# RMS norm statistics with a token per row in a hybrid diffusion backbone

**Profile.** One profiled execution on the slowest core, in us unless ns is written; L12 is line 12 of the kernel. 1 busy time (PEld: TensorE's weight loads), 2 busy tenths in 40 slices (PEclk: granted clock), 3 DMA queues, 4 the chain that ended last, 5 costly groups with the idle time before them and its releaser, 6 DMA issues.

```text
span 3998.1 us, 57586 instructions
## 1 busy us (share of the span) xinstructions
PE 3837.8 (96%) x21170; PEld 3352.6 (84%) x21170; DVE 2909.3 (73%) x4491; ACT 1684.9 (42%) x2936; POOL 2281.8 (57%) x1240
## 2 busy tenths in 40 slices
PE   6978899999999999999989989999999999999997
PEld 5756898888888888888869989888888888888886
DVE  3775218899875499999973321889987549999997
ACT  3265323557676432232231131355667642222223
POOL 1101224666666688888842222466666668888884
PEclk8999999999999999999989999999999999999998
DMA  5302324788888899999944312478888889999994
GB/s 202 135 1 80 127 85 138 267 286 300 306 303 310 311 335 324 325 320 332 336 151 174 116 58 85 135 256 280 300 302 301 311 313 341 315 330 316 326 335 162
DMA packets 395800, 972.44 MB, mean 243 GB/s; under 512 B 32048, under 2 KB 221232, under 8 KB 381744
## 3 DMA queue, kind: packets, MB, share of 16 engines
q1 hardware_dynamic: 301664, 630.72, 46.3%
q0 software_dynamic: 92160, 335.59, 22.7%
q10 hardware_dynamic: 1744, 3.21, 0.2%
HBM read 835.37 MB, written 133.96 MB: 242 GB/s over the span
## 4 chain that ended last, share of the span: by engine, by line
PE 56%; issue 27%; POOL 11%; DVE 3%; DMA 1%; ACT 1%; DVEq 0%; ACTq 0%; POOLq 0%
PE PS L775 33%; PE PS L763 15%; PE PS L565 5%; POOL SL L445 4%; POOL ROWS L452 4%; POOL SL L436 3%; PE PS L755 2%; DMA ROWS<-u_exp,EI 1%; DVE ROWS L1268 1%; PE PS L716 1%; DVE OH L1257 1%; DVE PO L1194 0%; DVE TS L1189 0%; ACT SH L996 0%; DVE EQ L1234 0%
## 5 line engine op out<-in xcount | busy, mean ns | idle before, releaser
L445 POOL TENSOR_TENSOR SL<-RW,SH 128x1024 fp32r<-128x1024 f32 x512 | 1335.2, 2608 | 728.9 <-ACT SH L996 714.3
L996 ACT CAST SH<-RW 128x1024 fp32r<-128x1024 f32 x512 | 537.3, 1049 | 1410.6 <-PE PS L775 806.3
L763 PE MATMUL PS<-HH,SH 128*128 128x480 f32 x2048 | 799.6, 390 | 6.3 <-POOL SL L445 5.0
L775 PE MATMUL PS<-WH,SH 128*128 128x480 f32 x2048 | 776.9, 379 | 2.1 <-ACT GE L1002 1.3
L763 PE MATMUL PS<-HH,SL 128*128 128x480 f32 x2048 | 776.0, 379 | 0.0
L763 PE MATMUL PS<-HL,SH 128*128 128x480 f32 x2048 | 775.9, 379 | 0.0
L775 PE MATMUL PS<-WH,SL 128*128 128x480 f32 x2048 | 775.0, 378 | 0.0
L775 PE MATMUL PS<-WL,SH 128*128 128x480 f32 x2048 | 774.9, 378 | 0.0
L436 POOL TENSOR_TENSOR SL<-RW,SH 128x1024 fp32r<-128x1024 f32 x84 | 202.3, 2412 | 818.8 <-ACT SH L820 818.8
L1318 DVE TENSOR_TENSOR WL<-GL,WH 128x480 fp32r<-128x480 f32 x256 | 535.2, 2091 | 19.7 <-ACT WH L1035 16.3
L452 POOL DMA_INDIRECT ROWS<-v_exp,EI x320 | 420.8, 1315 | 59.5 <-issue 44.0
(11 more groups left out here) (171 smaller groups left out, 5260.3 us busy)
## 6 DMA issues: line engine op xcount, KB each, us to landing
RW<-u_blk SPq DMA_DIRECT2D x256, 512.0 KB, 4.6
RW<-v_blk SPq DMA_DIRECT2D x256, 512.0 KB, 6.3
gate_acts<-GE SPq DMA_DIRECT2D x256, 240.0 KB, 3.4
router_weights<-GT SPq DMA_DIRECT2D x60, 1024.0 KB, 4.9
GB<-router_weights SPq DMA_DIRECT2D x32, 1920.0 KB, 14.4
GL<-gate_acts SPq DMA_DIRECT2D x256, 240.0 KB, 5.5
RW<-wstream SPq DMA_DIRECT2D x100, 512.0 KB, 4.5
AW<-wpairs SPq DMA_DIRECT2D x40, 1024.0 KB, 5.1
```

Source lines behind the costliest of these rows:

```text
L445: nc.gpsimd.tensor_tensor(SL[:, r % 2], RW[:, r % RAW], SH[:, r % 2].bitcast(F32), ALU.subtract).then_inc(raw_used, 1)
L763: last = mm(PS[:, n % 2, NG:NS], w[:, n % 2, j], a[:, j, NG:NS], start=(j == 0 and q == 0), stop=(j == DJ - 1 and q == 2))
L775: last = mm(PS[:, dj, NG:NS], w[:, k % 2, dj], a[:, k, NG:NS], start=start, stop=stop)
L996: nc.scalar.copy(SH[:, r % 2], RW[:, r % RAW]).then_inc(hi_done, 1)
```

**Timings so far.**

| what | before |
|---|---|
| median of 3 runs | 4002.82 us |
| lowest, highest | 4002.64, 4007.94 us |
| the profiled execution | 3999.92 us |
| its span in the trace | 3998.1 us |
| TensorE busy | 3837.8 us (96%) |
| VectorE busy | 2909.3 us (73%) |
| ScalarE busy | 1684.9 us (42%) |
| GpSimd busy | 2281.8 us (57%) |
| root of the statistics, 128x640, 5 times | 0.79 us each |
| reciprocal of them, 128x640, 5 times | 4.15 us each |
| scaling of a chunk, 128x640, 40 times | 0.82 us each |
| granted TensorE clock, mean | 0.986 |

**Task.**

```python
def rmsnorm(x, g):
    xf = x.astype(jnp.float32)
    y = xf * lax.rsqrt(jnp.mean(xf * xf, axis=-1, keepdims=True) + EPS)
    return (y * g.astype(jnp.float32)).astype(x.dtype)

def modulate(h, shift, scale):
    return h * (1 + scale) + shift
...
hp = modulate(rmsnorm(xp, norm_mix[i]), sh_m_c, sc_m_c)
hs = modulate(rmsnorm(xs, norm_mix[i]), sh_m_s, sc_m_s)
```

**Patch.** The squares become the stationary operand, 128 tokens at a time, and one column of MEAN the moving one, so that a token's mean square lands on one partition: five columns of PSUM for 640 tokens. Root and reciprocal are taken on 128x5. VectorE then builds five diagonal matrices DG from them, and two products of MEAN with DG, of 512 and of 128 columns, put each token's factor, divided by 1024, on all partitions in PSUM. The scaling reads it from there and multiplies by 1024.

```diff
         def variance(n, j):
             pe.wait_ge(sq_done, NORM_STEPS[n] + j + 1)
             at, sq = at_var(n), squares_of(n, j)
-            last = mm(PSf[:, at:at + NS], MEAN, sq[:, 0:NS], start=(j == 0), stop=(j == DJ - 1))
-            if n not in (2, 4):
-                last = mm(PSf[:, at + NS:at + NT], MEAN, sq[:, NS:NT], start=(j == 0), stop=(j == DJ - 1))
+            tiles = TT - 1 if n in (2, 4) else TT
+            for t in range(tiles):
+                last = mm(PSf[:, at + t:at + t + 1], sq[:, t * P:(t + 1) * P], MEAN[:, 0:1],
+                          start=(j == 0 and t == 0), stop=(j == DJ - 1 and t == TT - 1))
             last.then_inc(var_done, 1)
 
         def variance_prompt(n):
             pe.wait_ge(sq_done, NORM_STEPS[n + 1])
             for j in range(DJ):
-                last = mm(PSf[:, NS:NT], MEAN, H[:, j, NS:NT], start=(j == 0), stop=(j == DJ - 1))
+                last = mm(PSf[:, TT - 1:TT], H[:, j, NS:NT], MEAN[:, 0:1], start=False, stop=(j == DJ - 1))
             last.then_inc(var_done, 1)
+
+        def spread_roots(n):
+            pe.wait_ge(dg_done, n + 1)
+            out = rr_ps(n)
+            mm(out[:, 0:NS], MEAN, DG[:].rearrange("p t q -> p (t q)")[:, 0:NS], start=True, stop=True)
+            mm(out[:, NS:NT], MEAN, DG[:, TT - 1], start=True, stop=True).then_inc(rr_done, 1)
...
         for j in range(DJ):
             variance(0, j)
+        spread_roots(0)
         modulation("ada", 8, N_FIRST)
...
         def root(n):
             act.wait_ge(var_done, NORM_STEPS[n + 1])
-            nc.scalar.activation(RR[:], PSf[:, at_var(n):at_var(n) + NT], ACT.Sqrt, bias=EP[:]).then_inc(rt_done, 1)
+            nc.scalar.activation(SV[:], PSf[:, at_var(n):at_var(n) + TT], ACT.Sqrt, bias=EP[:]).then_inc(rt_done, 1)
...
         def norm(n):
             dve.wait_ge(rt_done, n + 1)
-            v.reciprocal(RR[:], RR[:])
+            v.reciprocal(SV[:], SV[:])
             dve.drain()
+            v.tensor_tensor(DG[:], ID.unsqueeze(1).to_broadcast([P, TT, P]),
+                            SV[:].unsqueeze(2).to_broadcast([P, TT, P]), ALU.mult).then_inc(dg_done, 1)
+            dve.wait_ge(rr_done, n + 1)
 
             def scaled(j):
-                v.tensor_tensor(H[:, j], X[:, j], RR[:], ALU.mult).then_inc(xn_done, 1)
+                v.scalar_tensor_tensor(H[:, j], rr_ps(n), float(D), X[:, j], ALU.mult, ALU.mult).then_inc(xn_done, 1)
```

More of the change, by code:

```diff
@@ L148, in hybrid_step @@
     TW = tiny("TW", 1)
+    SV = tiny("SV", TT)
     assert at_small[0] <= off[0]
@@ L192, in hybrid_step @@
     CC, _ = sb("CC", [P, NT], F32, at=at_CAND)
-    RR, _ = sb("RR", [P, NT], F32, at=at_CAND + 2560)
+    DG, _ = sb("DG", [P, TT, P], F32, at=at_CAND + 2560)
     PS = nc.alloc_psum_tensor("PS", [P, 8, 512], F32)
@@ L214, in hybrid_step, with rr_ps @@
     HTOK_PS = PSf[:, 1024:2048]
+    def rr_ps(n):
+        at = 2048 if n else 1024
+        return PSf[:, at:at + NT]
     IOTA_PS = PSf[:, 2048:2048 + NKEY]
@@ L233, in hybrid_step @@
     aw_in, aw_used = [sem(f"aw_in{k}") for k in range(2)], sem("aw_used")
+    dg_done, rr_done = sem("dg_done"), sem("rr_done")
     sq_done, var_done, rt_done, xn_done = sem("sq_done"), sem("var_done"), sem("rt_done"), sem("xn_done")
@@ L599, in project @@
                 variance(norm, DJ - 1)
+                spread_roots(norm)
         pe.sem_inc(proj_done, 2)
@@ L804, in experts @@
             variance_prompt(2 * l + 2)
+            spread_roots(2 * l + 2)
         experts(0, "pq")
```

**After the run.** The edit cost 0.6% of the run time.

| what | before | after |
|---|---|---|
| median | 4003.06 us (4 runs) | 4029.97 us (4 runs) |
| lowest, highest | 4002.64, 4007.94 us | 4024.69, 4031.20 us |
| ratio, 95% interval | | 1.006 (1.0048 to 1.0072) |
| span of the profiled execution | 3998.1 us | 4029.4 us |
| granted TensorE clock, mean | 0.986 | 0.977 |

The change made the kernel slower by 0.6%. A second series had the changed kernel at 4025.92 us beside 4004.5 us, ratio 1.0052 (1.0037 to 1.0067). The medians of that series include one disturbed run of the kernel before (5128.23 us) and one of a variant (20703.26 us, the one with the spreading moved), which shift them by less than 1 us; the ratios and their intervals leave both out.

What follows compares the result with a forecast made beforehand. The prediction took each norm as a serial chain with nothing else running, its one-column products bound by weight loads at half clock. Terms: +12 +6 +6 -3 = +21 us, less some overlap, gave 4020 us, range 3996 to 4030.

Steps and rivals of the forecast that it cites:

- One-column products don't lift the clock: Statistics of norms 0, 2 and 4: TensorE expected to stay at half clock (0.50), where wide squares' products climbed to 1.00.
- The price of such a product: One-column statistics products, each bound by its weight load: 0.234 us at half clock, 0.117 at full.
- A round of eight: Eight one-column instructions in norms 2 and 4: 1.87 us at half clock or 0.94 at full, against 0.86 for wide ones.
- The chain from the sums to the first scaled tile: End of each norm's sum to first scaled tile: 5.1 us shrinks to 2.7 to 3.8, gaining 1.3 to 2.4 per norm.
- Norms 2 and 4: Norm 2's sums take 15.0 us instead of 9.3, the prompt's 3.7 instead of 2.1, chain 1.3 less: +6 us; norm 4 same.
- Norm 0: Ten instructions a round take 18.7 us instead of 11.2, +7.5, and the spreading adds 4: +12 us in the sum.
- the spreading ahead of the modulation: Norm 0: the spreading stands ahead of modulation products that started at 41.40, on which the first H waits: +4 us.
- Norms 1 and 3: These norms stand behind dense products and were to gain 1.3 us each, -3 us in the sum.
- some overlap: Whole kernel: an unspecified deduction from the summed +21 us, giving the forecast of 4020 us.
- The way to the other side: Weight loads keep the clock up; norms 1 to 4 gain 1.8 us each, norm 0 loses 3: about 3999 us; within 0.2%: 0.28.

Runs made afterwards that it cites:

- the repeat of this kernel: The changed kernel once more with no edit, on the same chip as the other follow-up kernels: 4025.92 us, ratio 1.0052 to the kernel before.

**Why the prediction was right.**

The prediction was 4020 us in a range of 3996 to 4030, with slower as the likeliest outcome; measured were 4029.97 us, at the very edge of the range, and 4025.92 us in a second series. The direction and its main cause were foreseen; that the first median still lies within the range, by 0.03 us, is luck.

The main cause of the loss is TensorE's clock in the statistics of norms 0, 2 and 4. In every trace of the changed kernel it stayed at half (0.50) while TensorE ran one-column products there, through 17.2 us of unbroken products in norm 0 and 17.2 us in norm 2. The number that shows it: with the same instructions and weight loads moving 128 columns instead of one, the clock rose within the products and the kernel took 4001.95 us, 24 us less than the changed kernel in the same rounds, and no more than the kernel before (ratio 0.9992, 0.9979 to 1.0005). With the change made only in norms 1 and 3 the time was also that of before (4007.01 beside 4004.5 us, ratio 1.0001).

Point by point:

- "One-column products don't lift the clock": right, in norms 0, 2 and 4. The ground for it was thin: a stretch of 5 us of the kernel before, of two-column and 256-column products, in which the clock stayed at half.
- The price of such a product was put at 0.234 us at half clock and 0.117 at full; measured are 0.213 and 0.112 us from start to start. The row behind the estimate was eight instructions with the end of the last one in it. A round of eight took 1.71 us, not 1.87: norm 2's sums took 13.8 and 3.55 us instead of 15.0 and 3.7.
- The chain from the sums to the first scaled tile was to shrink from 5.1 us to 2.7 at full clock or 3.8 at half; measured 4.0 at half, and 2.9 where 128 columns had brought the clock to full (2085.00 to 2087.87).
- Norms 2 and 4 were to cost 6 us each: 5.7 to 5.9 and 3.9 to 4.1 us. In norm 2 two errors cancel: the sums cost 5.9 us more and not 7.3, and 0.9 us, for which the prediction had no term, came in the first products behind the norm, where the clock rose 5.4 us after their start instead of 3.3. Norm 4 has no products behind it, and its sums cost 5.4 us more.
- Norm 0 was to cost 12 us: 13.3 and 12.9. The longer sums gave 6.0, not 7.5, and the spreading ahead of the modulation 4 (it starts at 51.69 instead of 41.40 us), as foreseen. The prediction had nothing for what follows: 1.8 us in the modulation, whose 32 first instructions took 2.63 us instead of 1.93 since the clock rose only within them and whose later chunks are loaded into buffers that it sets free, and 1.2 us in the first products of the attention, which began at 71.16 instead of 59.03 us and had half clock until 77.1 instead of 62.2 us. Putting the spreading behind the first two pairs of chunks took 4.9 us off the whole kernel (4021.03 us), and left norm 0 at +8.0 us.
- Norms 1 and 3 were to gain 1.3 us each: -1.3 and -2.1 in the two traces for norm 1, -0.3 and -1.0 for norm 3.
- The step that missed is the end of the sum. The terms gave +21 us, and 4 us were taken off as "some overlap"; no run shows an overlap, and the loss was 27 and 21 us in the two series. And nothing was put on the stages between the norms, which in the first trace hold 9.7 us of the 31.3: the first experts' stage has 5.8 of them and the convolution mixer 3.9. The first shows +3.0 to +5.8 us in all kernels run, whatever was changed in them, at full clock, and is not explained. In the second the clock fell to half behind two idle times of 3.77 and 2.75 us that every kernel has, and stayed there for longer in the changed one; why is not shown.
- The way to the other side, a clock kept up by the weight loads, was priced at 3999 us. The weight loads alone did not keep it up. With 128 columns moving the clock rose by other means, and the kernel took 4001.95 us. So even then the change wins nothing that can be measured: norms 1 to 4 gained 8.4 us in that trace, norm 0 lost 4.4 and the other stages 5.1.

The Trainium skill, page "TensorE: Matmul & The Clock Gate", Part 1, says that "the default state is throttled, and activity releases the throttle", and ties it to how busy the engine has been. By that rule, read as busy time, norm 2 would have run as in the variant with 128 columns. The traces agree for the wide products and differ for those of one column, where matmuls and weight loads were both busy in 100% of the time and the clock stayed at 0.50 for 17.2 us; the measurement decides: in this kernel busy time alone did not bring the rise.

**What to carry to other kernels.**

A product with its operands exchanged has the same multiplications and far fewer streamed columns. Between dense products at full clock it cost no more here than the wide form (1.03 beside 1.08 us); where the engine came to it at half clock, the clock stayed at half for it and for what followed. So price such a stage at half clock, and read from a trace whether the clock ever rose while products of that width ran. A small vector step on a serial chain is worth shortening only after its replacement's own products and handovers are priced at the clock that they will find: 4 us of reciprocal saved were 1.1 us of chain here. And a wait put into TensorE's order delays all that stands behind it: place it where that engine idles anyway.

**What the runs showed that was not expected.**

- More work was faster: 128 times the streamed columns, at the same number of instructions, took 10.2 us instead of 13.8 in norm 2 and 24 us off the kernel. At half clock the instructions with 128 columns and those with a single column both start 0.213 us apart, and at full clock both 0.112 us, so the additional columns cost nothing at either.
- The clock also fell from full to half while one-column products ran. In norm 3 of the kernel after, the dense products ended at 2381.2 us, and 30 instructions with one column followed with hardly a pause. The stretches there (columns as above, the clock behind POOL):

```profile
2380.00:2382.00 2.00, 2.00 (x18) 2.00 (x17) 0.37 (x2) 0.55 (x1) 0.00 (x0) 1.00 0.00 0
2382.00:2384.00 2.00, 1.84 (x17) 1.75 (x17) 0.76 (x2) 1.24 (x2) 1.42 (x1) 1.00 0.00 0
2384.00:2385.00 1.00, 1.00 (x9) 1.00 (x8) 0.00 (x0) 0.00 (x0) 0.93 (x1) 0.73 0.00 0
2385.50:2387.00 1.50, 0.29 (x1) 0.29 (x2) 1.02 (x2) 0.04 (x1) 0.00 (x0) 0.50 0.59 117
```

TensorE is busy in 100% of the third stretch, and the clock falls within it, ahead of the idle time; the spreading at 2386.71 then runs at half. In the repeat of this kernel it fell 1.1 us after the last one-column product. With 128 columns moving, the clock was still at full for the spreading of norm 3, which took 1.12 us for its 512 columns instead of 2.08:

```profile
2364.61 1.12 PE L570 MATMUL PS<-DG,CO 128*128 128x512 f32 x2 [1.48 <-DVE DG L1148]
```

This is why norm 3's chain kept 4.0 us with one column and took 2.9 (2363.13 to 2365.99) with 128.
